# Expert loops written out, gelu in two parts, pauses between producers and VectorE's readers, and weights requested before modulation

### Which function is being tuned?

```python
def trunk_layer(x, l, mod, P, rope, cache):
    shift_m, scale_m, gate_m, shift_f, scale_f, gate_f = jnp.split(mod, 6, axis=-1)
    h = rms_norm(x, P['norm_mix'][l]) * (1.0 + scale_m) + shift_m
    o, st = even_mixer(...) if l % 2 == 0 else odd_mixer(...)
    x = x + gate_m * o                       # out projection, gated residual
    h = rms_norm(x, P['norm_ffn'][l]) * (1.0 + scale_f) + shift_f
    x = x + gate_f * peer(h, P['peer_w_q'][l], P['peer_sub_keys'][l], P['peer_u'][l], P['peer_v'][l])
...
# peer: idx and gate are (tokens, 8 heads, 16) from two top-16 lists of product keys
a = jax.nn.gelu(jnp.einsum('td,thkd->thk', xc, jnp.take(u_tab, ic, axis=0), preferred_element_type=F32))
return jnp.einsum('thk,thkd->td', (gc * a).astype(v_tab.dtype), jnp.take(v_tab, ic, axis=0))
```

### What does the change do?

The expert rounds are written out without loops and without the slots `aslot` and `wslot`: dots land in `dots`, and both the diagonals and VectorE's sums read `w_all` directly. Gelu and the multiplication by the gate are done for the first 112 experts and then for the last 16. The first v row initializes `acc` by a multiplication in place of a memset. `pause(n)` yields n empty pieces: two before modulation, two after its squares, one after its square root, two after the projections of the attention input. In `out_project` and in the state-space output, VectorE's addition comes two pieces or one piece after its matmuls. Weights of the first projections are requested before modulation, those of the out projection before attention; `meet` no longer waits for weight loads.

```diff
-            marks = [c.now() for c in (dve_did, act_did, pe_did, *dma_groups, w_in[0], w_in[1]) if c.n]
+            marks = [c.now() for c in (dve_did, act_did, pe_did, *dma_groups) if c.n]
...
+        def pause(n):
+
+            for _ in range(n):
+                yield
+
         def modulate(l, which, tiles, norm, keep_gate=True):
...
+            yield from pause(2)
             meet()
...
             squares = act_did.now()
+            yield from pause(2)
...
             std_ready = act_did.now()
+            yield
...
+        def columns(w_dram, col0, ncols):
+
+            return load_weights(w_dram.rearrange("(k p) n -> p k n", p=P)[:, :, col0:col0 + ncols],
+                                lambda a: a[:, 0:8 * ncols].rearrange("p (k n) -> p k n", k=KD))
...
+        def out_project(loaded, tiles, cat, ready):
+
+            n_t = len(tiles)
+            items = {}
+            for step in range(2 * n_t + 2):
+                if step < 2 * n_t:
+                    half, n = step // n_t, step % n_t
+                    slot, w, w_mark = loaded[half]
+                    i = items[step] = take(1)
                     w_last[slot] = [filled(i)]
...
+                if step > 1:
+                    done = step - 2
 
                     @block.vector
                     def _(dve):
-                        dve.wait_ge(*filled(i))
-                        add_gated(dve, t, half, bank(i), empties(i), mod[:, 2], view("TMP", 0, 512))
-                    yield
+                        dve.wait_ge(*filled(items[done]))
+                        add_gated(dve, tiles[done % n_t], done // n_t, bank(items[done]), empties(items[done]), mod[:, 2], view("TMP", 0, 512))
+                yield
...
+            out_w = out_weights(I["even_w_out"][0])
             yield from attention([(t, hd) for t in range(n_t) for hd in range(4)], scores, weights, values, keep)
...
         def prepare_experts(l, tiles, keep_gate=True):
+            query_w = [query_columns(l, blk) for blk in range(2)]
             ready = yield from modulate(l, 1, tiles, I["norm_ffn"], keep_gate)
-            yield from route_scores(l, tiles, ready)
+            yield from route_scores(l, tiles, ready, query_w)
...
+            n, u_step = 0, RING
+            while n < HK:
+                if n % RING == 0 and not done:
                     u_step = u_every()
+                if n == FIRST_DOTS:
+                    gelued = gelu(0, FIRST_DOTS)
...
+            first_weights = weigh(0, FIRST_DOTS, gelued)
+            last_gelued = gelu(FIRST_DOTS, HK)
             acc = h[:, t]
 
-            @block.vector
-            def _(dve):
-                dve.wait_ge(*gelued)
-                if k:
-                    dve.wait_ge(w_staged, ROUNDS * k)
-                nc.vector.tensor_tensor(w_all, dots, gate[:, t], ALU.mult).then_inc(*dve_did.up())
-            weighted = dve_did.now()
-
-            @block.vector
-            def _(dve):
-                link(dve, dve_did, nc.vector.memset(acc, 0.0))
-
-            def stage_weights(act, r, parity):
-
-                if not isinstance(r, int) or ROUNDS * k + r > 1:
-                    act.wait_ge(acc_used, r * ND + ND * (ROUNDS * k - 1))
-                act.sem_inc(w_granted, 1)
-                nc.scalar.copy(wslot[:, parity], w_all[:, bass.ds(r * RING, RING)]).then_inc(w_staged, 1)
-                act.wait_ge(w_staged, r + (ROUNDS * k + 1))
...
+            n, v_step = 0, RING
+            while n < HK:
+                if n % RING == 0 and not done:
+                    v_step = v_every()
+                if n == RING:
+                    last_weights = weigh(FIRST_DOTS, HK, last_gelued)
+                scale_diagonals(n, n + v_step)
                 piece()
...
+                sum_rows(n, n + v_step)
+                n += v_step
...
-        experts(1, 0, beside, lambda: HK, lambda: RING)
+        experts(1, 0, beside, lambda: RING, lambda: RING)
```

More of the change, by code:

```diff
@@ L640, in modulate, with project @@
             return last_emptied(i0 + 1)
-        def project(w_dram, col0, ncols, places, dst, ready):
-            slot, w, w_mark = load_weights(w_dram.rearrange("(k p) n -> p k n", p=P)[:, :, col0:col0 + ncols],
-                                           lambda a: a[:, 0:8 * ncols].rearrange("p (k n) -> p k n", k=KD))
+        def columns(w_dram, col0, ncols):
+            return load_weights(w_dram.rearrange("(k p) n -> p k n", p=P)[:, :, col0:col0 + ncols],
+                                lambda a: a[:, 0:8 * ncols].rearrange("p (k n) -> p k n", k=KD))
+        def project(w_dram, col0, ncols, places, dst, ready, loaded=None):
+            slot, w, w_mark = loaded or columns(w_dram, col0, ncols)
             for n in places:
@@ L749, in add_gated, with out_weights @@
             link(dve, dve_did, nc.vector.tensor_tensor(x[:, t, cols], x[:, t, cols], tmp512, ALU.add))
[L751 to L757, removed]
+        def out_weights(w_dram):
+            return [load_weights(w_dram.rearrange("(k p) n -> p k n", p=P)[:, :, half * 512:(half + 1) * 512],
+                                 lambda a: a.rearrange("p (k n) -> p k n", k=KD)) for half in range(2)]
+        def out_project(loaded, tiles, cat, ready):
[6 more added lines that the diff above has]
+                    i = items[step] = take(1)
                     w_last[slot] = [filled(i)]
@@ L784, in aux, with s5 @@
             return view("Z", 5120 + start, size, parts)
-        def s5(tiles, hT_ready, beside_scan=None):
+        def s5(tiles, in_w, hT_ready, beside_scan=None):
             T = len(tiles) * P
@@ L792, in s5 @@
             u_c = view("Z", 0, 4096, n_ch).rearrange("p (g s c) -> p g s c", g=G, s=S)
-            slot, w, w_mark = load_weights(I["even_w_in"][0].rearrange("(k p) n -> p k n", p=P)[:, :, 0:512],
-                                           lambda a: a.rearrange("p (k n) -> p k n", k=KD))
+            slot, w, w_mark = in_w
             for s in range(S):
@@ L988, in s5, with add_y @@
             toep_in = w_in[t_slot].now()
-            def add_y(i, g):
+            def add_y(i, g, taps_added):
                 @block.vector
@@ L993, in _ @@
                     dst = u_c[:, g:g + 4].rearrange("p g s c -> p (g s c)")
+                    if taps_added:
+                        dve.wait_ge(*tap_items[g // 4])
                     dve.wait_ge(*filled(i))
@@ L1008, in _ @@
                     ins.then_inc(*fills(i))
-                add_y(i, 4 * b)
+                if b:
+                    add_y(i - 1, 4 * b - 4, False)
                 tap_items.append(emptied(i))
                 yield
+            add_y(i, 28, False)
+            last_y = None
             for hf in range(2):
@@ L1030, in _ @@
                         ins.then_inc(*fills(i))
-                    @block.vector
-                    def _(dve):
-                        dve.wait_ge(*tap_items[4 * hf + b])
-                    add_y(i, 16 * hf + 4 * b)
+                    if last_y:
+                        add_y(*last_y, True)
+                    last_y = (i, 16 * hf + 4 * b)
                     yield
+            add_y(*last_y, True)
             y_ready = last_emptied(i)
@@ L1105, in mixer0 @@
             prompt = tiles == PROMPT
+            in_w = columns(I["even_w_in"][0], 0, 512)
             hT_ready = yield from modulate(0, 0, tiles, I["norm_mix"])
@@ L1110, in mixer0 @@
             pace[0] = 1
-            oaT, oa_ready = yield from s5(tiles, hT_ready, v_project)
+            oaT, oa_ready = yield from s5(tiles, in_w, hT_ready, v_project)
             yield from v_project
@@ L1294, in _ @@
                     dve.wait_ge(*done[-1])
+            out_w = out_weights(I["even_w_out"][0])
             yield from attention([(t, hd) for t in range(n_t) for hd in range(4)], scores, weights, values, keep)
             meet()
-            yield from out_project(I["even_w_out"][0], tiles, lambda k: oaT[:, k, :] if k < 4 else obT[:, k - 4, :], [oa_ready])
+            yield from out_project(out_w, tiles, lambda k: oaT[:, k, :] if k < 4 else obT[:, k - 4, :], [oa_ready])
         def mixer1(own, new, seen):
@@ L1305, in mixer1 @@
             last_t = seen[-1]
+            blocks = ((0, 512), (512, 256), (768, 512))
+            in_w = [columns(I["odd_w_in"][0], col0, n) for col0, n in blocks[0:2]]
             hT_ready = yield from modulate(1, 0, new, I["norm_mix"])
@@ L1330, in mixer1 @@
             pace[0] = 4
-            for col0, n in ((0, 512), (512, 256), (768, 512)):
-                yield from project(I["odd_w_in"][0], col0, n, range(len(new)), lambda b, col0=col0, n=n: zo(new[b])[:, col0:col0 + n], hT_ready)
+            for blk, (col0, n) in enumerate(blocks):
+                yield from project(I["odd_w_in"][0], col0, n, range(len(new)), lambda b, col0=col0, n=n: zo(new[b])[:, col0:col0 + n], hT_ready,
+                                   in_w[blk] if blk < 2 else None)
             z_ready = last_emptied(state["items"] - 1)
```

(147 more changed lines are left out.)

### Where does the old version spend its time?

The page is one execution under the profiler, slowest core; times in us unless marked ns, Lnnn a source line. Parts: engine busy times, 40 slices in busy tenths (PEclk is TensorE's granted clock), DMA queues, the critical chain, the costliest instruction groups (busy, mean ns, idle before and its releaser), DMA issues.

```text
span 5605.4 us, 32401 instructions
## 1 busy us (share of the span) xinstructions
PE 2798.8 (50%) x8269; PEld 1342.1 (24%) x8269; DVE 3481.6 (62%) x6803; ACT 663.6 (12%) x1692; POOL 2588.6 (46%) x2564
## 2 busy tenths in 40 slices
PE   7756567401772464476447605846712750715417
PEld 1433333200231223012223401424201420201102
DVE  6031532599647648635684796686877489486785
ACT  1111221000110110011021101211101110101001
POOL 0000000144554555346365544755735577777776
PEclk9667658755885786689679857968955885957769
DMA  5231002276789988789798977999878889999999
GB/s 198 107 76 55 2 30 80 77 235 231 268 300 308 352 342 327 284 306 390 271 352 322 339 253 255 353 347 352 306 253 344 328 325 404 402 404 393 410 394 381
DMA packets 471191, 1563.52 MB, mean 279 GB/s; under 512 B 49804, under 2 KB 64012, under 8 KB 466140
## 3 DMA queue, kind: packets, MB, share of 16 engines
q0 software_dynamic: 368640, 1342.34, 63.8%
q1 hardware_dynamic: 102392, 219.36, 11.3%
HBM read 1549.24 MB, written 12.29 MB: 279 GB/s over the span
## 4 chain that ended last, share of the span: by engine, by line
DVE 30%; PE 23%; DMA 21%; POOL 15%; issue 8%; ACT 1%; SPq 1%; DVEq 1%; POOLq 0%; ACTq 0%
POOL arena L1763 15%; DVE arena L1806 13%; DMA arena<-in_peer_u_dram,arena 7%; DMA arena<-in_peer_v_dram,arena 4%; PE ps L1613 4%; PE ps L658 3%; PE ps L768 3%; DMA arena<-in_ada_w_dram 3%; DVE arena L1895 2%; PE ps L1883 2%; PE ps L314 2%; PE ps L807 2%; PE ps L1884 2%; DMA arena<-in_odd_w_in_dram 2%; DMA arena<-in_peer_w_q_dram 1%
## 5 line engine op out<-in xcount | busy, mean ns | idle before, releaser
L1763 POOL DMA_INDIRECT arena<-in_peer_u_dram,arena x1280 | 1221.4, 954 | 2135.1 <-DVE arena L1729 1088.1
L1763 POOL DMA_INDIRECT arena<-in_peer_v_dram,arena x1280 | 1367.0, 1068 | 867.7 <-PE ps L1884 406.4
L1806 DVE CUSTOM_DVE_ANT_0 arena<-arena,ps 128x1024 f32<-128x1024 f32 x1280 | 1509.9, 1218 | 179.0 <-DMA arena<-in_peer_u_dram,arena 83.4
L1895 DVE SCALAR_TENSOR_TENSOR arena<-arena 128x1024 f32<-128x1024 f32 x640 | 822.4, 1285 | 801.1 <-DMA arena<-in_peer_v_dram,arena 666.0
L1883 PE MATMUL ps<-arena 128*128 128x512 f32 x1280 | 739.7, 661 | 355.7 <-DMA arena<-in_peer_v_dram,arena 327.0
L1884 PE MATMUL ps<-arena 128*128 128x512 f32 x1280 | 684.1, 617 | 0.0
L1906 PE MATMUL ps<-arena 128*128 128x512 bf16 x20 | 9.5, 573 | 1070.6 <-DVE arena L1806 1070.6
L1883 PEld LDWEIGHTS ps<-arena 128*128 128x128 f32 x1280 | 214.0, 198 | 778.4 <-DMA arena<-in_peer_v_dram,arena 423.0
L1613 PE MATMUL ps<-arena 128*128 128x128 f32 (+2 forms) x1280 | 298.8, 393 | 85.7 <-DMA arena<-in_peer_w_q_dram 85.7
L1884 PEld LDWEIGHTS ps<-arena 128*128 128x128 f32 x1280 | 255.5, 200 | 330.4 <-issue 330.4
L1876 ACT ACTIVATE arena<-arena 128x128 f32<-128x128 f32 x640 | 239.7, 398 | 760.7 <-PE ps L1884 757.6
(11 more groups left out here) (232 smaller groups left out, 2802.0 us busy)
## 6 DMA issues: line engine op xcount, KB each, us to landing
arena<-in_ada_w_dram SPq DMA_DIRECT2D x24, 2048.0 KB, 9.8
arena<-in_peer_w_q_dram SPq DMA_DIRECT2D x20, 2048.0 KB, 18.1
arena<-in_peer_u_dram,arena POOLq DMA_INDIRECT x1280, 7.2
arena<-in_peer_v_dram,arena POOLq DMA_INDIRECT x1280, 6.4
arena<-in_even_w_in_dram SPq DMA_DIRECT2D x8, 2048.0 KB, 17.6
arena<-mod_rows SPq DMA_DIRECT2D x10, 1536.0 KB, 8.2
arena<-in_odd_w_in_dram SPq DMA_DIRECT2D x6, 2048.0 KB, 13.4
arena<-in_odd_w_out_dram SPq DMA_DIRECT2D x6, 2048.0 KB, 18.0
```

Of the source, the lines that this page charges most:

```text
L1763: nc.gpsimd.indirect_dma_start(out=ring[:, j, :], out_offset=None, in_=table, in_offset=bass.IndirectOffsetOnAxis(ap=expert[:, t, n:n + 1] ...
L1806: nc.vector.tensor_tensor_reduce(ring[:, j, :], ring[:, j, :], h_banks, 1.0, 0.0, ALU.mult, ALU.add, kept).then_inc(u_used, 1)
L1895: nc.vector.scalar_tensor_tensor(acc, ring[:, j, :], wslot[:, parity, j:j + 1], acc, ALU.mult, ALU.add).then_inc(acc_used, 1)
```

### How long did it take before?

| | before |
|---|---|
| time, median of 3 | 5623.36 us |
| profiled execution, its own time | 5607.19 us |
| its span | 5605.4 us |
| TensorE (PE) busy | 2798.8 us (50%) |
| VectorE (DVE) busy | 3481.6 us (62%) |
| ScalarE (ACT) busy | 663.6 us (12%) |
| GpSimd (POOL) busy | 2588.6 us (46%) |
| DMA | 1563.52 MB, mean 279 GB/s; gathers 1342.34 MB |
| instructions | 32401 |

### Faster or slower?

Run time went down by 3.0%.

The changed kernel takes 5457.7 us (median of 4 runs, 5446.01 to 5473.68) against 5622.35 us before: ratio 0.9702, 95% interval 0.9682 to 0.9723. That is 165 us less, inside the forecast range of 5270 to 5550 us.

A forecast was written before the change was run, and what follows sets the result against it. VectorE's stalls in the middle were taken to starve the gather ring, with DMA bounding the end. 195 us of stalls, 25 us before the experts and 10 us in the last tiles: 5623 - 230 = 5393, forecast 5395 us, range 5270 to 5550 us.

The forecast's parts named there:

- What bounds the kernel: From about 1300 us on: VectorE's stalls in the middle starve the eight-slot gather ring; in the last stretch DMA is full.
- the 10 us counted for them: Last tiles, with expert rows alone: bound by DMA, so they gain little, some 10 us.
- 357 us of stalls, 55% of them won, 195 us: 1088 to 4800 us: VectorE's waits for out projections, key norm projections, staged weights and gelu; the rest becomes v row waits.
- The gelu, 50.7 us counted: VectorE's gelu wait, 1088 to 4800 us: aimed at by computing the first 112 gelus while 16 dots are still to do.
- Early requests counted only before the first gather, 25 us in all: Stage before the experts: requests ahead of modulation hide loads such as the 9.95 us one, about 25 us in all.
- The way to the other side: Added pauses delay routing past the next tile's turn; two gaps of 125 us end at 5650 us; slower by over 0.5%: 0.05.

### Why the total was right and its parts were not

**The main cause.** Most of the gain comes from weight loads that no longer stand in front of the matmuls beside the experts. With the weight requests moved ahead (and weight loads left out of the meeting points, as that needs) and nothing else, the kernel took 5516.14 us against 5620.24 us, 104 us less, where the full change gives 165 us. In the kernel before TensorE waited 222.5 us between 1088 and 4800 us for input, query and out projection weights, with single waits up to 44.6 us; with the requests alone 48.1 us were left. VectorE, which serves that work in program order, waited behind it, and TensorE's own half of the v rows stood behind it too: GpSimd's gathers stopped ten times for over 12 us until TensorE had used a row, 224 us in sum, and only three times, 90 us, with the requests alone. Splitting the requests gave 69 us for those ahead of modulation and 40 us for those ahead of attention, each mainly with its own wait cut. The pauses and later additions alone saved 47 us (5573.18 us); they and the requests together, with the expert rounds of before, gave 5445.57 us, as fast as the full change.

**What bounds the kernel: right in the main.** The forecast was that VectorE's stalls in the middle starve the ring of gathered rows, while the tail is bound by DMA. Between 3300 and 3800 us the traffic went from 306 to 350 GB/s, while the last two turns stayed at 680 us in sum (335.7 + 344.5 before, 333.3 + 346.7 after); the 10 us counted for them did not come. What it left out is TensorE: the ring also starved where TensorE stood for weights with gathered rows in its slots. The Trainium skill, Perfetto Trace Analysis, section Roofline, says that one core alone is bounded by its 16 DMA engines at about 435 GB/s in total; by that rule, the trace agrees in that the tail is flat at 396 and 403 GB/s in both kernels, a little below the figure.

**357 us of stalls, 55% of them won, 195 us: the step that failed.** It took every stall of VectorE at one rate. At 55%, 116 us of it stood for the stalls behind the out projection and the key norm (210.9 us), and 80 us for those behind the staged weights and the gelu (145.7 us). The pauses, later additions and requests, aimed at the first pair, saved 175 us together (5620.24 to 5445.57 us); the new expert rounds, aimed at the second, saved nothing, alone (5633.78 us) or with the rest (5457.7 after 5445.57 us). What a removed stall was worth hung on what stood behind it:

- Requests made the late producer itself earlier. They took 59.1 us from the wait behind the out projection, 40.9 us from the one behind the key norm and 35.4 us from the one behind the staged weights, and saved 104 us.
- Pauses and later additions put other pieces in front of the reader. They took 144.4 us from the first two waits, nearly all of the gelu's and 97.8 us of waits for norm and modulation rows that the forecast had not counted, and saved 47 us; the wait for v rows grew by 213.1 us up to the end of the span. TensorE still waited 253.6 us for the same three kinds of weights.
- The new expert rounds removed the staging copy, and VectorE's wait of 95.0 us behind it vanished; v row waits grew by 106.2 us. The copy had been late mostly because ScalarE first had to copy out projections whose weights were late (for the three longest waits, 60.4 us, TensorE had stood 18.90, 12.40 and 17.92 us for weights). That stayed as it was, and the diagonals for TensorE's rows stood in the same line: GpSimd's gathers still stopped ten times for over 12 us behind TensorE, 220 us in sum. The stall had only changed its name.

**The gelu, 50.7 us counted: won by another part than the forecast said.** Of it, 45.1 us was a single wait, in which ScalarE first copied out the rows of the next layer's modulation, one after the other as TensorE made them. Computing the first 112 gelus earlier did not help with that: with the new expert rounds alone 35.6 us of the wait still stood. With the pauses and later additions alone, and the gelu in one piece, it was 3.1 us.

**Early requests counted only before the first gather, 25 us in all: wrong in place and size.** The first gather started at 1092 us after 1088 us. There the query weights hid their 9.95 us load, but the load of the sub keys took its place with 5.90 us. The requests pay where gathers run beside them, 104 us in all, and the forecast had no term for them there.

**The way to the other side: not taken.** The forecast's strongest rival was that the added pieces delay a routing past the turn that needs it. Turn 8 grew from 334.7 to 404.2 us, as work moved later, but GpSimd waited for a routing only once, before the first gather, and the eight turns in sum fell by 165 us.

So 230 us were forecast and 165 us measured. That the sum lies in the range is partly luck: 80 us for the expert rounds, 25 us before the first gather and 10 us in the tail did not come, and about half of that was made up because pauses, later additions and requests brought 175 us where 116 us had been counted, most of it by the requests beside the gathers, for which nothing was counted.

### What carries over to other kernels?

A wait list names what ended a wait, not what it is worth: follow the engine that was waited for one step further, and if it was itself waiting for a load, move the request of that load ahead of whatever does not need it. In this kernel stalls were worth most when their producer got earlier, less when other work was put in front of them, and nothing when only the instruction that the list named was removed and what it had stood behind was left. Look also at the engine that issues the gathers: where its long stops stay, as with the new expert rounds, the time stays.

### What did the runs show of the hardware that was not expected?

A 2 MB weight load takes about twice as long beside the gathers. Median times from issue to landing in the kernel before: query weights 9.6 us before the first gather and 19.6 us after it, weights of the modulation rows 8.9 and 16.8 us, input weights of layer 0 11.2 and 23.0 us. The Trainium skill, DMA: Bandwidth & Descriptors, section Issuing engines are not separate DMA queues, says that transfers started by different engines run on the same 16 DMA engines and interleave; the trace agrees, in that SyncE's loads land later where GpSimd's gathers run.

Requests ahead have a small cost of their own. With the weights ahead of modulation alone, VectorE's wait for the norm rows of the expert stage rose from 27.3 to 61.4 us. The norm rows are now requested behind 4 MB of weights; that this is the reason is argued from the order, not shown by a run. With the pauses, with or without the early requests, this wait is gone from the list.
